# A two-layer decoder trunk with expert retrieval: other places for the gathered v rows, reordered modulation and transposes, later loads of two inputs, and a last result stored by halves

### What does this kernel compute?

```python
for l in range(2):
    sh1, sc1, g1, sh2, sc2, g2 = split(silu(c) @ w_ada[l] + b_ada[l], 6)
    h = rms_norm(x) * (1 + sc1) + sh1
    q, k, v, qi, ki, wi, cu = split(h @ w_in[l])
    attn = dsa_attention(norm_rope(q), norm_rope(k), v, rope(qi), ln_rope(ki), wi)  # top 64 keys
    conv = silu(layer_norm(causal_conv31(glu(cu)), conv_ln_g[l], conv_ln_b[l]))
    mixed = concat(rms_norm(attn) * ga, rms_norm(conv) * gc)
    x = x + g1 * (mixed @ w_out[l])
    h2 = rms_norm(x) * (1 + sc2) + sh2
    # PEER: 8 heads, the 16 best of 128 x 128 experts each, per token
    e, g = choose_experts(h2 @ peer_wq[l], sub_keys[l])       # 128 experts per token
    coef = softmax(g) * gelu(h2 . exp_u[l][e])                # 128 u rows per token
    x = x + g2 * sum(coef * exp_v[l][e])                      # 128 v rows per token
```

### What was edited?

`V_GROUPS` gets other numbers, six groups are put between the pieces of the modulation in block 1's tail, and the limit ahead of `eT` goes from 22 to 30. `ada` writes the bias first, waits for the weights after that, and does one output half after the other within a piece. `proj_turned_wide` waits for hT behind its opening matmuls. In block 0 the h2 transposes for PSUM stand behind the first query product, ScalarE makes the first diagonals after it has copied hT, and the second halves of mT and h2T are scaled by VectorE. LayerNorm's factors of layer 0 and the second half of x are loaded from SyncE's queue ahead of q's pieces, with a semaphore of their own. The last `take_y` takes each half of y when it is done, and the last tokens are stored by halves of the columns.

```diff
-V_GROUPS = [((3, 4), 5, (6, 6, 7), 8), ((4, 5, 6, 7), 7, (7, 8, 8), 9)]
+V_GROUPS = [((4, 6), 7, (8, 9, 10), 11), ((4, 5, 6, 7), 9, (10, 11, 12), 13)]
...
-            eng.dma_start(ln_gb[:, 0, :], conv_ln_g[l, :].partition_broadcast(P)).then_inc(small_landed[l], 16)
-            eng.dma_start(ln_gb[:, 1, :], conv_ln_b[l, :].partition_broadcast(P)).then_inc(small_landed[l], 16)
-        SMALL = 16 * 10
+        def ln_loads(eng, l):
+            eng.dma_start(ln_gb[:, 0, :], conv_ln_g[l, :].partition_broadcast(P)).then_inc(ln_landed, 16)
+            eng.dma_start(ln_gb[:, 1, :], conv_ln_b[l, :].partition_broadcast(P)).then_inc(ln_landed, 16)
+        SMALL = 16 * 8
...
+                if (name, h) == (("q", 0), 0):
+                    ln_loads(sp, 0)
+                    sp.dma_start(xs[:, 1, :], x[0, P:2 * P, :]).then_inc(x_landed[1], 16)
...
-            for t in range(2):
-                sp.wait_ge(x_done, 3 + t)
-                sp.dma_start(out[0, t * P:(t + 1) * P, :], xs[:, t, :]).then_inc(out_stored, 16)
-            sp.wait_ge(out_stored, 32)
+            sp.wait_ge(x_done, 3)
+            sp.dma_start(out[0, 0:P, :], xs[:, 0, :]).then_inc(out_stored, 16)
+            for q in range(2):
+                cols = slice(q * 512, q * 512 + 512)
+                sp.wait_ge(x_half, q + 1)
+                sp.dma_start(out[0, P:2 * P, cols], xs[:, 1, cols]).then_inc(out_stored, 16)
+            sp.wait_ge(out_stored, 48)
...
-            pool.dma_start(xs[:, 1, :], x[0, P:2 * P, :]).then_inc(x_landed[1], 16)
...
-            def ada(p, where):
+            def ada(p, where, between=()):
+                between = list(between)
...
+                            pe.matmul(oq, pick.to_broadcast([L * 12, 32]), brow[:, q * P:(q + 1) * P],
+                                      start=True, stop=False)
+                            if plus_one:
+                                pe.matmul(oq, ones[0:1, 0:32], ones[0:1, :], start=False, stop=False)
+                    ws = piece(name, 0, 2, opened=True)
+                    for h in range(4):
+                        if h:
+                            ws = piece(name, h, 2)
+                        for cc, (b, o) in enumerate(banks):
+                            for j in range(2):
+                                k = 2 * h + j
+                                for q in range(4):
+                                    ins = pe.matmul(o[32 * q:32 * q + 32, 0:P], cact[:, k:k + 1].to_broadcast([P, 32]),
+                                                    ws[:, j, 512 * cc + q * P:512 * cc + (q + 1) * P],
+                                                    start=False, stop=k == KT - 1)
+                            if h == 3:
+                                ins.then_inc(full[b], 1)
+                        if h < 3:
+                            ins.then_inc(piece_used, 1)
+                        if between:
+                            between.pop(0)()
...
+                if rhs_ready:
+                    pe.wait_ge(*rhs_ready)
...
+                        if (p, a, q) == (PARTS - 1, 31, 0):
+                            ins.then_inc(y_half, 1)
...
+                def show_h2():
+                    pe.wait_ge(pv_taken, p + 1)
+                    for k in range(KT):
+                        ins = pe.transpose(ps[:, HB + k // 4, (k % 4) * P:(k % 4 + 1) * P], hT[:, k, :], ident[:, :])
+                    ins.then_inc(h2_in_psum, 1)
...
                         proj_turned(("wq", p, b_), ("qp", p, b_), hT)
+                        if b_ == 0:
+                            show_h2()
                         subkeys(b_)
...
-                ada(p, "tail")
+                ada(p, "tail", [lambda n=n: v_to(p - 1, at[3] + n) for n in range(10, 16)])
...
-                v_to(p - 1, 22)
+                v_to(p - 1, 30)
                 pe.wait_ge(sel_ready, 4 * (p + 1))
                 turn4(("eT", p), [expert[:, :]])
...
-                    make_diags(p, 0, 1, 2, 3)
...
+                if p == 0:
+                    make_diags(p, 0, 1, 2, 3)
...
-                for q in range(2):
+                for q in range(2 if p else 1):
                     evac_scaled(("mT", p, q), q, mixedT_ready, gcol)
...
+                if p == 0:
+                    name = ("mT", p, 1)
+                    o = wait_full(dve, name)
+                    for i in range(4):
+                        ins = ts(hT[:, 4 + i, :], o[:, i * P:(i + 1) * P], gcol[:, 4 + i:5 + i], None, ALU.mult)
+                    give(ins, name)
+                    dve.sem_inc(mixedT_ready, 1)
...
+                    dve.wait_ge(mod_ready, 1)
+                    name = ("h2T", p, 1)
+                    o = wait_full(dve, name)
+                    for i in range(4):
+                        k = 4 + i
+                        ins = ts(hT[:, k, :], o[:, i * P:(i + 1) * P], modcol[:, l, 4, k:k + 1], modcol[:, l, 3, k:k + 1],
+                                 ALU.mult, ALU.add)
+                    give(ins, name)
+                    dve.sem_inc(h2T_ready, 1)
```

More of the change, by code:

```diff
@@ L649, in ada @@
                     name = ("ada", l, b_)
-                    ws = piece(name, 0, 2)
+                    next_is("block", name)
                     banks = [open_job(*n) for n in jobs_of(name)]
[L652 to L659, removed]
-                                                    ws[:, j, 512 * cc + q * P:512 * cc + (q + 1) * P],
-                                                    start=k == 0, stop=False)
-                        if h < 3:
-                            ins.then_inc(piece_used, 1)
                     if (l, b_) == (0, 0):
@@ L719, in proj_wide, with proj_turned_wide @@
                         between[h]()
-            def proj_turned_wide(name, rhs, between=()):
+            def proj_turned_wide(name, rhs, between=(), rhs_ready=None):
                 next_is("block", name)
@@ L965, in second @@
                 pe.wait_ge(skT_ready, 4 * (l + 1))
+                def show_h2():
[3 more added lines that the diff above has]
+                    ins.then_inc(h2_in_psum, 1)
                 if p:
                     pe.wait_ge(u_used, p * P)
-                pe.wait_ge(pv_taken, p + 1)
-                for k in range(KT):
-                    ins = pe.transpose(ps[:, HB + k // 4, (k % 4) * P:(k % 4 + 1) * P], hT[:, k, :], ident[:, :])
-                ins.then_inc(h2_in_psum, 1)
+                    show_h2()
                 def subkeys(b_):
@@ L1206, in second @@
                     ada(p, "out")
-                for q in range(2):
+                    act.sem_inc(mod_ready, 1)
+                for q in range(2 if p else 1):
                     evac_scaled(("h2T", p, q), q, h2T_ready, modcol[:, l, 4, :], modcol[:, l, 3, :])
@@ L1305, in take_y @@
                 l, t = divmod(p, 2)
-                dve.wait_ge(v_used, (p + 1) * P)
                 dve.wait_ge(g2_ready, 2 * (l + 1))
                 for q in range(2):
+                    if q == 0 and p == PARTS - 1:
+                        dve.wait_ge(y_half, 1)
+                    else:
+                        dve.wait_ge(v_used, (p + 1) * P)
                     cols = slice(q * 512, q * 512 + 512)
                     seq_(tt(gy[:, :], ps[:, YB + q, :], g2[:, cols], ALU.mult), y_taken if q else None)
-                    seq_(tt(xs[:, t, cols], xs[:, t, cols], gy[:, :], ALU.add), x_done if q else None)
+                    seq_(tt(xs[:, t, cols], xs[:, t, cols], gy[:, :], ALU.add),
+                         x_half if p == PARTS - 1 else x_done if q else None)
             def rotate(t, h0, nh):
```

17 lines of the change are left out of this document (10 added, 7 removed).

### Where does the old version spend its time?

How to read it: one execution, slowest core, us unless ns; L and a number is a source line. 1 busy time by engine, 2 the same in 40 slices (tenths; PEclk the granted TensorE clock), 3 DMA queues, 4 the chain that set the end, 5 groups by cost and what they waited for, 6 DMA issues and landing times.

```text
span 2038.1 us, 20684 instructions
## 1 busy us (share of the span) xinstructions
PE 1115.2 (55%) x7409; PEld 653.3 (32%) x7409; DVE 1064.1 (52%) x2929; ACT 276.1 (14%) x761; POOL 1016.3 (50%) x1133
## 2 busy tenths in 40 slices
PE   5988774146975476415597557622679340003554
PEld 4667553022552154313344126411337000000110
DVE  1746888845182355882418354597424628882000
ACT  3121233012000103300201011310210000000000
POOL 2601444645434644462345663366435466666664
PEclk8989786557987787756698767765889665555666
DMA  9847998988899999799699999899879699999997
GB/s 354 290 163 264 386 362 314 373 338 289 328 409 374 366 350 389 286 371 383 240 348 409 382 361 365 308 340 380 306 288 392 254 365 410 369 375 356 361 368 299
DMA packets 199175, 696.13 MB, mean 342 GB/s; under 512 B 23958, under 2 KB 23974, under 8 KB 199074
## 3 DMA queue, kind: packets, MB, share of 16 engines
q0 software_dynamic: 148080, 538.24, 69.5%
q1 hardware_dynamic: 50994, 156.58, 20.7%
HBM read 693.70 MB, written 1.05 MB: 341 GB/s over the span
## 4 chain that ended last, share of the span: by engine, by line
PE 35%; another core or an unknown queue 23%; issue 17%; DVE 9%; DMA 6%; POOL 5%; ACT 5%; SPq 0%; ACTq 0%; DVEq 0%; POOLq 0%
PE ps L738 6%; PE ps L713 6%; POOL rows L601 5%; PE ps L783 5%; PE ps L764 5%; PE ps L659 3%; DMA rows<-in_peer_v,v_at 3%; PE ps L686 2%; PE ps L632 2%; ACT diag_eq L1074 2%; PE ps L697 2%; DMA spread_c<-in_w_ada 1%; PE ps L728 1%; ACT hT L1040 1%
## 5 line engine op out<-in xcount | busy, mean ns | idle before, releaser
L601 POOL DMA_INDIRECT rows<-in_peer_v,v_at x512 | 485.2, 948 | 477.8 <-PE ps L783 306.2
L593 POOL DMA_INDIRECT rows<-in_peer_u,u_at x512 | 483.0, 943 | 471.8 <-DVE dots L1300 252.8
L1300 DVE CUSTOM_DVE_ANT_0 rows<-rows,ps 128x1024 f32<-128x1024 f32 x512 | 597.3, 1218 | 200.1 <-DMA rows<-in_peer_u,u_at 142.5
L783 PE MATMUL ps<-rows,spread_c 128*32 128x512 f32 x2048 | 340.0, 799 | 176.8 <-DMA rows<-in_peer_v,v_at 143.6
L783 PEld LDWEIGHTS ps<-rows,spread_c 128*32 128x32 f32 x2048 | 71.3, 131 | 399.4 <-issue 396.6
L738 PE MATMUL ps<-hT,wring 128*128 128x128 f32 x1248 | 162.7, 291 | 30.6 <-issue 30.6
L738 PEld LDWEIGHTS ps<-hT,wring 128*128 128x128 f32 x1248 | 155.6, 205 | 56.6 <-issue 56.6
L764 PE MATMUL ps<-diag_eq,hc 128*128 128x128 f32 x744 | 112.9, 316 | 66.2 <-issue 35.5
L659 PE MATMUL ps<-wring,cact 128*32 128x128 f32 x1184 | 83.2, 369 | 119.5 <-issue 99.4
L713 PE MATMUL ps<-wring,hT 128*128 128x512 f32 x288 | 141.2, 643 | 9.1 <-ACTq L1044 5.1
L764 PEld LDWEIGHTS ps<-diag_eq,hc 128*128 128x128 f32 x744 | 105.9, 227 | 73.9 <-issue 37.3
(11 more groups left out here) (221 smaller groups left out, 1195.1 us busy)
## 6 DMA issues: line engine op xcount, KB each, us to landing
wring<-in_w_in SPq DMA_DIRECT2D x43, 1024.0 KB
wring<-in_w_ada SPq DMA_DIRECT2D x37, 1024.0 KB
wring<-in_peer_wq SPq DMA_DIRECT2D x32, 1024.0 KB
wring<-in_w_out SPq DMA_DIRECT2D x13, 1024.0 KB
rows<-in_peer_u,u_at POOLq DMA_INDIRECT x512
rows<-in_peer_v,v_at POOLq DMA_INDIRECT x512
rows<-in_w_ada SPq DMA_DIRECT2D x6, 1024.0 KB, 14.1
spread_c<-in_w_ada SPq DMA_DIRECT2D x5, 1024.0 KB, 7.1
```

The costliest lines, as they stand in the source:

```text
L593: pool.indirect_dma_start(row(n), None, u_rows, bass.IndirectOffsetOnAxis(ap=u_at[:, p % 2, k:k + 1], axis=0)).then_inc(row_landed[n % SLO ...
L601: pool.indirect_dma_start(row(n), None, v_rows, bass.IndirectOffsetOnAxis(ap=v_at[:, p % 2, tok:tok + 1], axis=0)).then_inc(row_landed[n % ...
L783: ins = pe.matmul(ps[32 * g:32 * g + 32, YB + q, :], spread_c[:, g, a, :], row(n)[:, q * 512:q * 512 + 512], start=a == 0, stop=a == 31)
L1300: dve.tensor_tensor_reduce(out=row(n), in0=row(n), in1=h2_shown, scale=1.0, scalar=0.0, op0=ALU.mult, op1=ALU.add, accum_out=dots[:, k:k + ...
```

### How long did it take before?

| | |
|---|---|
| median of 3 runs | 2028.48 us (2026.36 to 2030.26) |
| the profiled execution | 2039.9 us, span 2038.1 us |
| mean granted TensorE clock | 0.728 of full |
| DMA | 696.13 MB, mean 342 GB/s |
| busy share of the span | PE 55%, PEld 32%, DVE 52%, ACT 14%, POOL 50% |

### What did the forecast say?

The DMA engines bound the kernel, so only their idle stretches, lead and tail can be won. Lead 10.7, block 1 10.6, block 2 10.0 + 2.0, block 3 26.4, end 1.8: 61.5 us, giving 1967 us; range 1946 to 2000.

### Did it help?

Run time went down by 2.9%.

The changed kernel takes 1971.44 us (median of 8 runs, 1966.16 to 1978.19), the kernel before 2030.4 us on the same chip (8 runs, 2026.36 to 2038.12): a ratio of 0.9705, 95% interval 0.9684 to 0.9725. The forecast was 1967 us. The profiled execution took 1973.53 us, its span is 1971.7 us, 66.4 us less than that of before. By the medians the gain is 59.0 us: the profiled execution of before (2039.9 us) was longer than all eight timed ones.

A forecast was written before the change was run, and what follows sets the result against it.

The forecast's parts named there:

- v groups in block 3: Earlier groups around the output projection regain 11.2 us of idle DMA, the limit of 30 ahead of eT 15.2: together 26.4.
- Block 1: Same v group places as in block 3, idle DMA time of 500 to 520 us regained: 10.6 us; later choice hidden.
- Block 2: Groups moved into TensorE's 8.64 us gap and ahead of the mixed rows regain idle DMA time: 12.0 us, taken as 10.0.
- The bias ahead of the coefficients: Bias matmuls first in the modulation; in block 2 this shortens the chain to the first v group, DMA at rest: 2.0 us.
- Lead: Time before the first gather falls 10.7 us: bias first 1.9 and 0.6, hT wait 2.6, later loads 2.6, split copies 3.0.
- hT wait: In the lead, opening matmuls run while ScalarE scales hT: 2.6 us; in blocks 2 and 3 nothing or up to 3.8 each.
- Second halves on VectorE and the later showing of h2: In block 0, copies shared by two engines and h2 transposes behind the first query product: 3.0 us, bounds 1.0 and 4.0.
- End: Last y and stores by halves: two VectorE steps leave the path, 1.4 us, and a smaller last store 0.4: 1.8.
- A: Instructions come late under a full DMA: one more stretch on the path gives 2007 us (0.04), two 2048 (0.04).
- B: DMA runs dry elsewhere; half of the 47.0 us of blocks 1 to 3 is idle again: 1990 us, chance 0.15.
- C: Only lead and end pay, the v gather being held by something else in each block: 2014 us, chance 0.03.
- D: More than the sum, as blocks 2 and 3 open earlier and late instructions fall better: 1948 us, chance 0.08.

The follow-up runs named there:

- v_both: The kernel before with the new V_GROUPS, six groups in block 1's tail and the eT limit at 30, nothing else: 1989.12 us, ratio 0.9736.
- v_groups: The kernel before with the new V_GROUPS alone, the limit ahead of eT still 22: 2048.78 us, ratio 1.0036.
- early_loads: The changed kernel with LayerNorm's factors and x's second half issued on SyncE's queue ahead of the fifth weight piece: VectorE's first u addresses at 182.65 us.
- ht_first: The changed kernel with the wait for scaled rows again ahead of the opening matmuls, in all blocks: VectorE's first u addresses at 182.28 us.
- act_pad: The changed kernel with 48 one-column copies on ScalarE ahead of its first work: 1973.4 us, ratio 0.9678 to the kernel before.
- dve_mt: The changed kernel with VectorE making both scaled copies of the turned mixed rows in blocks 1 to 3: 1972.72 us, ratio 0.9707 to the kernel before.
- split_off: The changed kernel with block 0's second-half copies back on ScalarE and h2 shown ahead of the first query product: VectorE's first u addresses at 178.85 us.
- bias_last: The changed kernel with the old order inside modulation pieces, bias behind the products, halves inside the rows' loop: VectorE's first u addresses at 180.85 us.
- fill_mt: The changed kernel with two more v groups behind (blocks 1, 3) or ahead of (block 2) the transposes, later numbers raised: 1955.42 us, 0.9587 to the kernel before.

### Why was the prediction right, and where its steps were not?

The sum was 61.5 us and the profiled span fell by 66.4; the execution with the profile took 1973.53, where 1978.4 was worked out. The mechanism held: idle DMA time fell where the v groups moved, and v_both gives 2.6% by itself. That the sum came so close is in part luck, since misses of opposite sign cancel: block 2 gave 4.7 us less than forecast, the u gathers behind blocks 1 and 2 8.4 us more. By steps:

*v groups in block 3*, 26.4: measured 25.4. The size was right. The eT part went as worked out (0.6 us of idle DMA time left of 15.2); of the 11.2 us ahead of the output projection 6.4 are still there, so the rest of the 25.4 came from elsewhere in the stretch. v_groups shows why it had to be one step: without the new limit block 3 gains nothing from the earlier groups. That the choice would come when group 30 lands was right too (1.15 us of idleness ahead of eT).

*Block 1*, 10.6: measured 12.0. The idle time of 500 to 520 us did not go to nothing: 20 x (1 - 0.66) = 6.8 us of the 10.6 are still there, for another reason, the late copies. That the stretch still gained 12 has to come from further on; weights and rows now share the DMA there, but no run separates that.

*Block 2*, 10.0: mis-sized, measured 5.3. VectorE starts its reciprocal 11 us behind the start of the last values product:

```profile
975.66 1.10 PE L830 MATMUL ps<-vals,mixed_use 128*128 128x64 f32 x8
...
986.67 0.20 DVE L1507 RECIPROCAL rinv<-rsum 128x8 f32<-128x8 f32 x1 [21.93 <-remote]
...
993.52 1.97 PE L645 MATMUL ps<-ident,hb 128*128 128x128 f32 x8 [13.38 <-DVE hb L1536]
```

It is so in four traces of 14 (the change, early_loads, ht_first and v_groups: 11.0 to 12.3 us); in the ten others it is 1.2 to 3.2. From the second to the third turn of the coefficients the first three take 460.1 to 463.6 us, and act_pad, dve_mt, split_off and bias_last, with the same v places, 455.6 to 457.4. So the late reciprocal goes with some 5 us of this whole block, which gained 8.0 us in the change and 11.0 to 12.8 in the four. The v stretch alone does not show it: it is 210.3 us in the change and 209.6 to 212.9 in the four, 2.7 to 6.0 less than before. So the term was too large with or without the late reciprocal, and what the v stretch lacked came behind it.

*The bias ahead of the coefficients*, 2.0 in block 2: the order is worth 1.1 us (bias_last), since TensorE has the high clock there now (0.97 granted, 0.50 before). The stretch of u gathers behind block 1 gained 7.7, of which 10.60 - 6.45 = 4.2 lies in the chain from the last modulation weights. I had counted only the bias; the rest of that chain got shorter by the clock (the index products of line 870 took 3.09 us, now 1.68). Another 3.8 us lies ahead of VectorE's glu, and its cause stays open.

*Lead*, 10.7: measured 10.3, but the terms are not those I wrote (each is good to some 1.3 us). Late loads 2.6: not measured, since early_loads did not put them back where they stood (3.8 at its place). hT wait 2.6: 3.5. Bias 1.9 + 0.6: 2.0. Second halves on VectorE and the later showing of h2, 3.0: nothing; this step failed. I had worked out correctly how much sooner hT is ready and had not asked when the query weights land. The means of the two kinds of lead differ by 10.8 us (178.8, and 189.6 over the four kernels with the old lead); the hT wait and the bias make 5.5 of it, and how the other 5.3 divide no run shows.

*End*, 1.8: of VectorE's four steps the first two now lie beside the products of the second half, as forecast:

```profile
1965.06 2.63 PE L805 MATMUL ps<-rows,spread_c 128*32 128x512 f32 x16 [2.65 <-DMA rows<-in_peer_v,v_at]
...
1966.25 0.69 DVE L1344 TENSOR_TENSOR gy<-ps,g 128x512 f32<-128x512 f32 x1 [174.49 <-PE ps L805]
1966.98 0.69 DVE L1345 TENSOR_TENSOR xs<-xs,gy 128x512 f32<-128x512 f32 x1
1967.70 1.94 SPq L562 DMA_DIRECT2D out_x<-xs  x2
1967.86 0.69 DVE L1344 TENSOR_TENSOR gy<-ps,g 128x512 f32<-128x512 f32 x1 [0.19 <-PE ps L805]
```

From the start of the last v group to the end of the span it is 6.6 us (1965.06 to 1971.7); before 9.7 (2028.36 to 2038.1). The group itself ran faster, 2.63 us against 3.64; so some 2 us are the edit's, near the 1.8. The other traces say it more cleanly: where the last group takes 3.64 us in both, the distance is 9.72 to 9.73 us in v_groups and v_both and 7.70 to 7.71 in five kernels with the new end, 2.0 us less.

*Rivals.* A, late instructions, did not show as one stretch more: the 128 modulation matmuls have 39.8 us of "issue" between 380 and 445 us, before 40.6. Nor does the trace show these gaps to be the fetching of instructions, as I had read them: of the two instruction queues one has no packet between 379.96 and 440.17 us, the other none between 367.70 and 475.64. B, idle DMA at another place, did not come (shares of 1.01 to 1.03 where I had looked for it); what is left is idle time at the old places, 6.8, 8.8 and 6.4 us in the three stretches shown above. The waits of 5 to 11 us just named were in no rival. C is refuted by v_both. D, 1948 us, is a ratio of 0.960, and fill_mt's 0.9587 shows that it was in reach, by other means.

**What the lateness is.** In the 14 traces there are 42 pairs of transposes and scaled copy in blocks 1 to 3. In 14 pairs the copy begins 0.7 to 1.2 us behind the transposes' start, in 28 it begins 2.6 to 7.3 us behind. All 28 late ones have a DMA share of 0.96 or more in the 5 us from the transposes' start. Of the 14 prompt ones 10 have 0.38 or less, 4 have 0.95 to 1.03. So in these traces the lateness comes only with a full DMA, and a full DMA does not always bring it. GpSimd's issuing goes along with it: 3 to 5 gathers in those 5 us in all late cases, none in the ten with a low share, 2 to 4 in the other four. No run separates the two, and none sets either by itself. Neither the engine (six late ones are VectorE's) nor 48 instructions more ahead moves it.

The page "Runtime: NRT & Kernel Launch" of the Trainium skill, section "Instruction fetch mechanics", says that instructions are fetched in blocks of 16 KiB (256 instructions), and that this is mostly hidden. The page of the changed kernel, part 3 (packets, MB, share), bears out the size of a block:

```profile
q8 instruction: 59, 0.97, 0.2%
```

That is 16 KB a packet. The lateness is not such a fetch: between the transposes' start at 493.77 and the second copy at 503.07 us the trace has no instruction packet on either queue. And its semaphore events tell where the time goes. The transposes that release the two copies end at 494.43 and 494.87, the semaphores that they raise rise at 499.54 and 503.05, and each copy starts 0.02 us behind its semaphore. It is so in all 23 late cases whose first rise is in the trace: 1.9 to 5.9 us from the transpose's end to the rise, 0.02 to 0.10 us from the rise to the copy. In the 12 prompt ones that have it the rise comes 0.01 us behind the end. The late reciprocals are the same (9.8 to 11.1 us, then 0.09). So the waiting engine is ready, and what is late is TensorE's signal. Matmul ends are modelled, so a late end of the transposes is not fully excluded; against it, in fill_mt TensorE began its next group at 497.13, ahead of both rises (500.06 and 503.56). Why the signal is late stays open.

### What carries over to other kernels?

A limit that holds back work until a choice is made and the places where that work is done ahead of it are best moved together: the places alone lost (1.0036), the limit alone gave 0.9911, both with the tail's groups 0.9736. Before a shorter step is priced, read what the next waits for; in the lead here it was the weights, and 3 us of neat rearrangement bought nothing that could be measured. Where the engine that bounds a stretch hands work to another and waits for it under a full DMA, put work that frees buffers between handing over and waiting: with it and later places for other groups the ratio was 0.9587 and 0.9612 against 0.9705, while moving the copies to another engine gave nothing. How much the filling gave by itself was not measured.

### What did the hardware show that I had not expected?

- A copy that waits for TensorE began 2.6 to 7.3 us behind the transposes' start in 28 of 42 cases, all under a DMA share of 0.96 or more; 0.7 to 1.2 us was the rest. In the 23 late ones with the event in the trace the copy began within 0.10 us of its semaphore's rise; the rise itself was late. The reciprocal on VectorE in block 2 began 11.0 to 12.3 us behind its product's start in four traces of 14, 1.2 to 3.2 in the rest.
- 128 modulation matmuls between 380 and 445 us stood 39.8 us with nothing waited for, as in the kernel before (40.6), though nearly everything around them had changed. It is not spread evenly: the gaps are of 0.3 to 2.4 us, most of them ahead of single matmuls, and the last 79 run without one.
